# Moving the requests for the V tiles of the dense stretch from SyncE to ScalarE

**Profiler page.** How to read it: one execution, slowest core, us unless ns; L and a number is a source line. 1 busy time by engine, 2 the same in 40 slices (tenths; PEclk the granted TensorE clock), 3 DMA queues, 4 the chain that set the end, 5 groups by cost and what they waited for, 6 DMA issues and landing times.

```text
span 3165.3 us, 31866 instructions
## 1 busy us (share of the span) xinstructions
PE 2858.5 (90%) x8826; PEld 1627.8 (51%) x8826; DVE 2356.4 (74%) x4860; ACT 787.8 (25%) x1477; POOL 1832.2 (58%) x1595
## 2 busy tenths in 40 slices
PE   8999799897999889969599986777999999999997
PEld 7887544443443334424244432254566666666664
DVE  5655688867688787878878989878667666677766
ACT  4765121121332323321221211355300000010000
POOL 0000357777778777777777777765455454455442
PEclk9999899998999999989699998888999999999999
DMA  5223499999999999999999999998999999999996
GB/s 190 96 98 108 187 329 372 403 381 360 397 372 373 388 360 406 405 372 374 371 385 360 361 330 338 335 348 306 349 397 404 391 394 397 401 387 383 390 399 246
DMA packets 320096, 1079.42 MB, mean 341 GB/s; under 512 B 32320, under 2 KB 65088, under 8 KB 318912
## 3 DMA queue, kind: packets, MB, share of 16 engines
q0 software_dynamic: 221184, 805.40, 67.1%
q1 hardware_dynamic: 97456, 267.46, 22.3%
q10 hardware_dynamic: 1296, 4.72, 0.4%
HBM read 1052.29 MB, written 25.17 MB: 340 GB/s over the span
## 4 chain that ended last, share of the span: by engine, by line
PE 62%; DVE 22%; DMA 6%; issue 4%; DVEq 3%; POOL 2%; ACT 2%; ACTq 0%; SPq 0%; POOLq 0%
PE ps L1083 14%; PE ps L1117 14%; PE ps L1126 14%; DVE u_area L1557 8%; PE ps L879 7%; PE ps L888 7%; DMA v_rows<-peer_v_dram,id_now 3%; DVE acc L1582 2%; PE ps L982 2%; PE ps L903 1%; PE ps L1106 1%; DMA u_area<-peer_u_dram,id_now 1%; POOL v_rows L541 1%; DVEq L1565 1%; PE ps L948 1%
## 5 line engine op out<-in xcount | busy, mean ns | idle before, releaser
L541 POOL DMA_INDIRECT v_rows<-peer_v_dram,id_now x768 | 948.3, 1235 | 600.0 <-DVE acc L1582 284.5
L1083 PE MATMUL ps<-v_rows,diag 128*128 128x512 f32 x1912 | 909.6, 632 | 242.3 <-ACT diag L726 157.7
L531 POOL DMA_INDIRECT u_area<-peer_u_dram,id_now x768 | 853.6, 1112 | 283.6 <-issue 209.1
L1083 PEld LDWEIGHTS ps<-v_rows,diag 128*128 128x128 f32 x1912 | 379.5, 203 | 726.8 <-issue 548.2
L1557 DVE CUSTOM_DVE_ANT_0 u_area<-u_area,x_now 128x1024 f32<-128x1024 f32 x512 | 603.5, 1223 | 89.5 <-DMA u_area<-peer_u_dram,id_now 82.3
L1117 PE MATMUL ps<-v_area,du 128*128 128x256 f32 x2048 | 462.6, 379 | 0.0
L1117 PEld LDWEIGHTS ps<-v_area,du 128*128 128x128 f32 x2048 | 389.1, 190 | 106.7 <-issue 60.3
L1582 DVE SCALAR_TENSOR_TENSOR acc<-v_rows,wact,acc 128x1024 f32<-128x1024 f32 x286 | 367.2, 1284 | 30.7 <-DMA v_rows<-peer_v_dram,id_now 3.2
L1557 DVE CUSTOM_DVE_ANT_0 u_area<-u_area,x_area 128x1024 f32<-128x1024 f32 x256 | 306.3, 1220 | 6.8 <-DMA u_area<-peer_u_dram,id_now 1.7
L716 ACT ACTIVATE hact<-hdot 128x8 f32<-128x8 f32 x96 | 20.0, 209 | 1140.4 <-DVE hdot L1557 1140.4
L879 PE MATMUL ps<-x_area,w_area 128*128 128x512 f32 x640 | 279.9, 592 | 0.0
(11 more groups left out here) (220 smaller groups left out, 2962.5 us busy)
## 6 DMA issues: line engine op xcount, KB each, us to landing
du<-u_t_dram SPq DMA_DIRECT2D x128, 512.0 KB, 11.9
dv<-peer_v_dram SPq DMA_DIRECT2D x128, 512.0 KB, 12.8
w_area<-w_mix_dram SPq DMA_DIRECT2D x64, 512.0 KB, 6.5
w_area<-w_q_dram SPq DMA_DIRECT2D x32, 576.0 KB, 6.9
gate_scratch<-stage SPq DMA_DIRECT2D x8, 2048.0 KB, 10.1
u_area<-peer_u_dram,id_now POOLq DMA_INDIRECT x768, 8.0
v_rows<-peer_v_dram,id_now POOLq DMA_INDIRECT x768, 7.9
w_area<-w_gb_dram SPq DMA_DIRECT2D x16, 640.0 KB, 5.3
```

What stands on the lines that cost most here:

```text
L531: eng.indirect_dma_start(u_ring[s], None, peer_u, bass.IndirectOffsetOnAxis(ap=id_now[:, H // 2 % 2, k:k + 1], axis=0)).then_inc(u_in[s], 16)
L541: eng.indirect_dma_start(v_ring[s], None, peer_v, bass.IndirectOffsetOnAxis(ap=id_now[:, H // 2 % 2, k:k + 1], axis=0)).then_inc(v_in[s], 16)
L1083: mm = eng.matmul(ps[:, j, :], diag[:, s, :], v_ring[s][:, j * HALF:(j + 1) * HALF], start=False, stop=False, skip_group_check=True)
```

**Timings so far.**

| | before |
|---|---|
| median of 3 runs | 3170.4 us (3164.44 to 3173.65) |
| profiled execution, its own time | 3167.0 us |
| its span | 3165.3 us |
| TensorE busy | 2858.5 us (90%) |
| VectorE busy | 2356.4 us (74%) |
| ScalarE busy | 787.8 us (25%) |
| GpSimd busy | 1832.2 us (58%) |
| dense stretch, first U product to last V product | about 2258 to 3148 us |
| DMA in 2500 to 2650 us | busy share 1.02, 390 GB/s |

**Computes.**

```python
def peer(x, wq, sub_keys, u_tab, v_tab):
    ...
    gate = jax.nn.softmax(top_s, axis=-1).astype(x.dtype)
    def block(args):
        xb, ib, gb = args
        u_sel = u_tab[ib]
        h = jnp.einsum('thkd,td->thk', u_sel, xb)
        act = jax.nn.gelu(h) * gb
        return jnp.einsum('thk,thkd->td', act, v_tab[ib])
    ...
x = layer_norm(ALPHA * x + peer(x, ...), ln2_g[l], ln2_b[l])
```

**Modification.** ScalarE requests V tile i right behind the gelu of tile i, in its own DMA queue, after the same wait for the V products of tile i-4. Ahead of the first one it also waits for the gate table to be written. SyncE keeps the U tiles and the gates.

```diff
                     eng.dma_start(dgt[i // 4 % 2].rearrange("p (k t) a -> p k (t a)", k=NSTAGE),
                                   g_d[:, :, i * STAGE:(i + 4) * STAGE].rearrange("k p n -> p k n")
                                   ).then_inc(dgt_in[i // 4 % 2], 16)
-                if i >= 4:
-                    eng.wait_ge(dv_mm, i - 3)
-                eng.dma_start(dv[i % 4][:, :], peer_v[i * P:(i + 1) * P, :]).then_inc(dv_in[i % 4], 16)
                 if i + 4 < NKEY:
                     eng.wait_ge(du_mm, i + 1)
                     tile_u(i + 4)
@@ -779,6 +776,12 @@
                 eng.wait_ge(du_mm, i + 1)
                 eng.activation(dg[i % 4][:, :], ps[:, TILE_BANKS[i % 4], 0:DT],
                                ACT.Gelu_apprx_tanh).then_inc(dg_ready, 1)
+                if i == 0:
+                    for k in range(2):
+                        eng.wait_ge(g_written[k], 16 * NSTAGE // 2)
+                if i >= 4:
+                    eng.wait_ge(dv_mm, i - 3)
+                eng.dma_start(dv[i % 4][:, :], peer_v[i * P:(i + 1) * P, :]).then_inc(dv_in[i % 4], 16)
```

**Effect.** About level: a run takes 0.20% more time than it did.

The changed kernel takes 3177.5 us (median of 12 runs, 3171.66 to 3184.25) against 3170.7 us for the kernel before (12 runs, 3164.44 to 3176.91). The ratio is 1.0020 with a 95% interval of 1.0011 to 1.0028: it is slower by some 6.8 us. The profiled execution has a span of 3173.8 us, 8.5 us more than before.

The account below looks back on a forecast made before the run. The prediction took TensorE to bound the dense stretch; 3170.4 us less 2 us at the start plus 3 us of stalls gave 3171.4, rounded to 3171 us, 8 times in 10 between 3163 and 3190 us.

Parts of the forecast that it names:

- within 0.3%: Whole kernel: forecast that the time changes by no more than 0.3% either way, given a chance of 0.64.
- What bounds the stretch: Dense stretch: TensorE was taken as the bound, one U and one V tile every 6.89 us with no gap.
- The first V tile and the first gates, now in separate queues, land sooner; I count 2 us back: Start of the dense stretch: shorter wait and faster V products give back at most 4.8 us, counted as 2 us.
- Late gelus make TensorE wait, some 3 us in all: Dense stretch: V requests behind late gelus have less lead; a few rounds stall 1 to 3 us, 3 us in all.
- What follows the last U tile is untouched: End of the kernel, after the last U tile: no change in time was claimed.
- The strongest rival: Dense stretch: late gelus cost 2 us a round plus 1.6 us slower products, 20 us, giving 3190 us; no separate chance.

**Why the time was right and the way to it was not.**

The forecast was 3171 us, no difference that counts, with 3163 to 3190 us as its range; the kernel takes 3177.5 us, 6.8 us (0.20%) more than before. The range and "within 0.3%" held, but by luck in part: of the three terms one had the wrong sign, one was at least five times too large and one was put at nothing, and all of them were small.

**What bounds the stretch: right.** TensorE takes a U and a V tile every 6.89 us with hardly a gap, before and after. From its first V product to its last run of V products it took 855.5 us before and 856.1 us after. So the change could cost only at the two ends, and there it did.

**Main cause: the gates land later.** Requested by ScalarE, V tiles travel in a second queue beside SyncE's. The gates (the weights by which VectorE multiplies the gelus, four tiles in a transfer), 512 KB in 1024 pieces of 512 B, took 20.5 and 21.5 us from issue to landing (medians of the two buffers) instead of 17.3 and 18.6 us; U and V tiles became faster. This costs time at two places. The spans of the two profiled executions differ by 8.5 us, and that is made up so (us; the first row is from the start of the span, the others each from one event to the next; the 18.4 us from there to the end are the same):

| | before | after | difference |
|---|---|---|---|
| first U product starts | 2257.99 | 2258.53 | 0.5 |
| to the first V product | 20.58 | 24.54 | 4.0 |
| to TensorE's last run of V products | 855.54 | 856.10 | 0.6 |
| to VectorE's product with the last gates | 0.77 | 4.21 | 3.4 |
| to the normalisations (11 us of weighted sums) | 12.04 | 12.05 | 0.0 |

The two large rows are the loss. The small ones can't be told from scatter: over the traces of all six kernels the first U product starts anywhere from 2254.0 to 2258.5 us. Four intervals, in us, from the trace of each of the six:

| | first gates, request to use | first U to first V product | last gates, request to use | last gate product behind TensorE's last run of V products |
|---|---|---|---|---|
| before | 14.8 | 20.6 | 14.2 | 0.8 |
| V tiles on ScalarE | 18.8 | 24.5 | 20.0 | 4.2 |
| the same, first four back on SyncE | 14.4 | 20.3 | 20.3 | 4.4 |
| the same, first four and last sixteen back | 15.6 | 21.5 | 17.1 | 1.3 |
| U tiles on ScalarE instead | 18.2 | 24.6 | 19.6 | 0.8 |
| V tiles on ScalarE, gates in rows of 4 KB | 4.7 | 24.7 | 7.6 | 0.8 |

**"The first V tile and the first gates, now in separate queues, land sooner; I count 2 us back": wrong in sign, 4.0 us lost.** The V tile did land sooner, the gates did not: 18.8 us from request to use instead of 14.8 us, and the V product needs both. In one queue the gates went first and the V tile waited behind them, which was the right order. In two queues three V tiles passed beside the gates; their 1.57 MB at the 401 GB/s of that stretch are 3.9 us by estimate. With the first four V tiles put back on SyncE and nothing else, the first gates took 14.4 us and TensorE waited 2.9 us instead of 7.1 us. With the U tiles on ScalarE instead of the V tiles, TensorE again waited 7.2 us: it matters that there is a second stream of large rows, not which.

**"Late gelus make TensorE wait, some 3 us in all": mis-sized, at most 0.6 us.** ScalarE waited for VectorE's dot products as often as before (21 times) and longer, 325.6 against 272.0 us. The gelu that was read as 6 us late, at 2720.25 us before the change, did not stand behind dot products: ahead of it ScalarE waited 9.65 us for another result of VectorE (`less`), and two table loads of 1.28 us came on top; there were 9 such waits in the stretch, 82.1 us, which the sum left out. Yet the lead sufficed. The sum took 12.2 us from the shared queue as the landing time of a V tile and only hoped that its own would be better; it was 7.8 us, and V tiles made TensorE's weight loads wait twice, 0.4 us each at most. The strongest rival, 20 us of such waits, did not appear.

**"What follows the last U tile is untouched": wrong, 3.4 us.** VectorE's last round of weighted sums starts behind its last product with the last gates, and the normalisations follow on it. Before the change VectorE had 2.3 us in hand there: it waited so long for the last gelu. The last gates took 20.0 us instead of 14.2 us, 5.9 us later against TensorE's last run; the time in hand took up some 2.4 us of that, and 3.4 us remained. With the first four and the last sixteen V tiles on SyncE, 108 tiles staying on ScalarE, the kernel took 3168.5 us beside 3168.6 us for the kernel before; with only the first four put back it took 3174.3 us. In the traces each repair took away most or all of its own loss (the way to the first V product 20.3 and 21.5 us against 24.5 us, the last gate product 1.3 us against 4.2 us behind). The medians are too coarse to price them one by one: against the kernel before, the change has 1.0011 to 1.0028, the first repair 1.0005 to 1.0028, both together 0.9993 to 1.0020, and these intervals overlap.

**Why small pieces lose.** Laid out so that a group of gates is one row of 4 KB per partition, the same 512 KB in the same two queues landed in 10.5 and 11.0 us, and VectorE's last gate product was back at 0.77 us behind TensorE. The pieces are not that slow in themselves: one such transfer that met almost no other landed in 4.8 us. In 22.6 us of full load the queue with the gates moved 1394 packets and the gathers' queue 1492, nearly one for one, but 1.84 MB against 5.41 MB. So the share that a transfer got beside others went by its pieces and not by its bytes. The Trainium skill, "DMA: Bandwidth & Descriptors", section "Queues, rings and completion order", says that each DMA engine goes in turn between the queues that have work, a packet at a time; a packet there is a group of descriptors, while the profile counts each row or piece. By that rule a third busy queue of 4 KB rows costs a transfer of 512 B pieces most, and the traces agree: some 3 us more for the gates, 2.6 us less for U tiles and 5.0 us less for V tiles. How many pieces go into one turn, no run here shows.

What stays open: the layout in rows also changed where the gates lie in memory, and that their size and not their place made them slow rests on the packet counts; the layout in rows did not remove the start wait (7.3 us), since writing the table in small pieces took 26.5 us for its last part instead of 12.3 us; and the spread of single runs, some 8 us either way, hides differences of 2 or 3 us between these kernels.

**What to carry to other kernels.**

A queue is also an order. Moving one stream out of a shared queue made it faster here at the expense of the transfers in small pieces that had gone ahead of it, while the total rate stayed (390 and 387 GB/s). Before splitting, find the transfer that is waited for at the start and at the end of the stretch, and keep the bulk behind it there, or ask for it earlier: 3.4 us more of lead hid the loss at the end.

An engine that is not on the long chain can still end it. When a sum declares the tail untouched, look for what the engine that finishes there waits for last, and how long: that wait is its reserve. Here it was 2.3 us, and its gates came 5.9 us later.

**What the runs showed of the hardware that was not expected.**

A transfer of 512 KB took 20 to 22 us in pieces of 512 B and 10.5 to 11.0 us in rows of 4 KB (medians of the two buffers), with the DMA engines full either way (busy share 1.01 from 2500 to 2650 us); one transfer in small pieces that met little else took 4.8 us. The Trainium skill, "DMA: Bandwidth & Descriptors", section "Specifications", puts 512 B as the least transfer that still runs at line rate. No run here tests that: in 4.8 us the 0.52 MB of the gates are 109 GB/s, and all queues together moved 302 GB/s in those 5 us. Under contention the same pieces cost a factor of two against rows of 4 KB, as the landing times show.

After the start wait TensorE ran its eight V products in 5.2 us instead of 3.6 us in both kernels. The granted clock, 1.00 of 2.4 GHz in the 8 us ahead of 2276 us in both, was 0.79 (a mean of the levels of 2.4 and 1.2 GHz) from 2276 to 2284 us before, and 0.71 then and 0.86 from 2284 to 2292 us after. A wait of 7.1 us cost no more in slow products than one of 3.2 us, and with the first four and the last sixteen V tiles on SyncE a wait of 4.1 us cost more: 6.7 us for the eight products, at 0.58 from 2276 to 2284 us. So the length of the wait alone did not set the price.
